# Order of conditioning slabs and weight slabs in the first up-projection of a two-block model kernel

### What is the reference?

```python
for li in range(DEPTH):                                     # DEPTH = 2
    mod = c_act @ w_ada[li] + b_ada[li]                     # [1, 6*1024]
    sh1, sc1, g1, sh2, sc2, g2 = jnp.split(mod[:, None, :], 6, axis=-1)
    mod_c = cc_act @ w_ada[li] + b_ada[li]                  # the same for the context
    ...
    x = x + g1 * merge(att, rec, four, w_out[li], dt)
    x = x + g2 * conv_ffn(modulate(rms_norm(x, norm2_w[li]), sh2, sc2),
                          w_up[li], conv_w[li], conv_b[li], w_down[li])
    ...

def conv_ffn(h, w_up, conv_w, conv_b, w_down):              # w_up [1024, 5632]
    u = h @ w_up
    up = jnp.pad(u, ((0, 0), (1, 1), (0, 0)))
    u = up[:, :-2] * conv_w[0] + up[:, 1:-1] * conv_w[1] + up[:, 2:] * conv_w[2] + conv_b
    gate, val = jnp.split(u, 2, axis=-1)
    return (jax.nn.silu(gate) * val) @ w_down
```

### Which lines change?

One list of counts differs. Before, one conditioning slab stood behind each of the weight slabs 0 to 19 of the first up-projection; after, two stand behind each of the weight slabs 0, 2, ..., 18, and none behind the others. With W for a weight slab and A for a conditioning slab, the order W A W A W A W A ... becomes W A A W W A A W ... The conditioning slabs, their order among themselves and all other stages stay.

```diff
         FILL = {"start": ([(0, n) for n in range(8)], [1] * 8),
                 ("w_in", 0): ([(0, n) for n in range(8, 18)], [1] * 10),
-                ("w_up", 0): ([(0, n) for n in range(20, 24)] + [(1, n) for n in (*range(8), *range(12, 20))], [1] * 20),
+                ("w_up", 0): ([(0, n) for n in range(20, 24)] + [(1, n) for n in (*range(8), *range(12, 20))], [2, 0] * 10),
                 ("w_in", 1): ([(1, n) for n in range(8, 12)], [0, 0, 1, 1, 1, 1]),
                 ("w_up", 1): ([(1, n) for n in range(20, 24)], [1] * 4)}
```

### What does the profiler show before the change?

One profiled execution on the slowest core, in us unless ns is written; L12 is line 12 of the kernel. 1 busy time (PEld: TensorE's weight loads), 2 busy tenths in 40 slices (PEclk: granted clock), 3 DMA queues, 4 the chain that ended last, 5 costly groups with the idle time before them and its releaser, 6 DMA issues.

```text
span 1954.7 us, 27524 instructions
## 1 busy us (share of the span) xinstructions
PE 1797.5 (92%) x11292; PEld 1498.2 (77%) x11292; DVE 1066.4 (55%) x1612; ACT 845.1 (43%) x1211; POOL 78.1 (4%) x135
## 2 busy tenths in 40 slices
PE   5999989699999999989898789987999899999999
PEld 3777766577777777877676678975999879889877
DVE  1333376745444454552637656766656655454475
ACT  2342443434323343344444445544433445565563
POOL 0000001200000000010000110001000000000010
PEclk9999987899999999999999889999999999999999
DMA  9653200024555442334220165544466555545562
GB/s 297 220 180 124 87 1 1 1 65 133 169 173 164 156 142 67 108 122 153 86 87 1 44 194 176 191 142 161 151 182 186 173 176 165 176 164 173 173 117 69
DMA packets 211595, 261.33 MB, mean 134 GB/s; under 512 B 4673, under 2 KB 173299, under 8 KB 211215
## 3 DMA queue, kind: packets, MB, share of 16 engines
q1 hardware_dynamic: 207850, 248.28, 39.2%
q0 software_dynamic: 3232, 11.15, 2.7%
q10 hardware_dynamic: 389, 0.15, 0.0%
HBM read 258.43 MB, written 1.12 MB: 133 GB/s over the span
## 4 chain that ended last, share of the span: by engine, by line
PE 71%; DVE 11%; DMA 6%; ACT 6%; issue 3%; SPq 1%; POOL 1%; DVEq 0%; ACTq 0%
PE acc L687 21%; PE acc L688 20%; PE acc L689 20%; DVE weights_low L1835 2%; DMA weights<-in_w_up_dram 2%; DMA weights<-in_w_in_dram 2%; ACT weights_high L1390 2%; DVE scratch L2022 2%; PE acc L728 2%; PE acc L940 2%; PE acc L1157 1%; PE acc L708 1%; SPq L1243 1%; DMA weights<-in_w_down_dram 1%; DVE small L2159 1%
## 5 line engine op out<-in xcount | busy, mean ns | idle before, releaser
L1835 DVE TENSOR_TENSOR weights_low<-weights,weights_high 128x2048 fp32r<-128x2048 f32 (+1 forms) x184 | 416.9, 2269 | 577.5 <-ACT weights_high L1390 577.4
L1390 ACT ACTIVATE weights_high<-weights 128x2048 fp32r<-128x2048 f32 (+1 forms) x184 | 348.5, 1897 | 643.5 <-DMA weights<-in_w_up_dram 190.6
L687 PE MATMUL acc<-normed_t_high,weights_high 128*128 128x256 f32 (+1 forms) x1824 | 581.6, 319 | 13.2 <-DVE weights_low L1835 12.2
L688 PE MATMUL acc<-normed_t_low,weights_high 128*128 128x256 f32 (+1 forms) x1824 | 567.6, 311 | 0.0
L689 PE MATMUL acc<-normed_t_high,weights_low 128*128 128x256 f32 (+1 forms) x1824 | 566.3, 310 | 0.0
L687 PEld LDWEIGHTS acc<-normed_t_high,weights_high 128*128 128x128 f32 x1824 | 349.0, 191 | 42.6 <-DVE weights_low L1835 14.3
L688 PEld LDWEIGHTS acc<-normed_t_low,weights_high 128*128 128x128 f32 x1824 | 346.6, 190 | 23.7 <-issue 4.3
L689 PEld LDWEIGHTS acc<-normed_t_high,weights_low 128*128 128x128 f32 x1824 | 346.5, 190 | 21.2
L687 PE MATMUL acc<-weights_high,normed_t_high 128*128 128x512 f32 (+1 forms) x792 | 315.0, 398 | 30.0 <-DVE normed_t_low L2191 24.6
L688 PE MATMUL acc<-weights_low,normed_t_high 128*128 128x512 f32 (+1 forms) x792 | 309.2, 390 | 0.0
L689 PE MATMUL acc<-weights_high,normed_t_low 128*128 128x512 f32 (+1 forms) x792 | 309.1, 390 | 0.0
(11 more groups left out here) (246 smaller groups left out, 1804.4 us busy)
## 6 DMA issues: line engine op xcount, KB each, us to landing
weights<-in_w_up_dram SPq DMA_DIRECT2D x44, 1024.0 KB, 7.2
weights<-in_attn_w_in_dram SPq DMA_DIRECT2D x40, 1024.0 KB, 5.1
weights<-in_w_ada_dram SPq DMA_DIRECT2D x38, 1024.0 KB, 5.4
weights<-in_conv_w_in_dram SPq DMA_DIRECT2D x32, 1024.0 KB, 5.7
weights<-in_w_in_dram SPq DMA_DIRECT2D x24, 1024.0 KB, 7.3
weights<-in_w_down_dram SPq DMA_DIRECT2D x20, 1024.0 KB, 5.0
arena<-in_w_ada_dram SPq DMA_DIRECT2D x8, 1024.0 KB, 9.6
weights<-in_w_out_dram SPq DMA_DIRECT2D x8, 1024.0 KB, 5.0
```

Source lines behind the costliest of these rows:

```text
L687: pe.matmul(o, ah, bh, start=start, stop=False)
L688: pe.matmul(o, ah, bl, start=False, stop=False)
L1390: act.activation(hi_slot(n)[:, 0:used], slot(n)[:, 0:used], ACT.Copy).then_inc(hi_in.sem, 1)
L1835: dve.tensor_tensor(slot(n, ring_lo)[:, 0:used], slot(n)[:, 0:used], hi_slot(n)[:, 0:used], ALU.subtract).then_inc(lo_in.sem, 1)
```

### What were the times without the change?

| | us |
|---|---|
| time, median of 3 (1948.16 to 1957.93) | 1951.24 |
| the profiled execution's own time | 1956.44 |
| its span in the profile | 1954.7 |
| TensorE matmuls busy (PE) | 1797.5 (92%) |
| VectorE busy (DVE) | 1066.4 (55%) |
| ScalarE busy (ACT) | 845.1 (43%) |

### What happened to the run time?

New time over old: 1.0437, so slower.

The changed kernel took 2039.38 us, median of four runs (2037.04 to 2045.71), against 1953.16 us before, median of four: 86 us more. The ratio estimated from all these runs is 1.0437, with a 95% interval of 1.0407 to 1.0468. The profiled execution is the longest of the four, 2045.71 us; its span is 2043.9 us.

A forecast was written before the change was run, and what follows sets the result against it. TensorE was taken to bound the first up-projection; ten exposed waits, 70 us, plus 14 us for the lower clock put the kernel 84 us above 1951, at 2035 us, with a range of 2012 to 2052.

The forecast's parts named there:

- Main cause: First up-projection: with three ring slots, ten weight slabs' loads can be issued only when TensorE has finished the previous weight slab.
- The exposed chain: Before weight slabs 1, 3, ..., 19: load, high part, low part and hand-overs, 9.9 us; 7.0 us exposed, ten times, 70 us.
- The load's time: Load of the weight slab behind each pair, first of a burst as conditioning loads are: 5.4 us, range 5.0 to 7.1.
- The clock: Behind each TensorE stall in the first up-projection: granted clock falls, adding 1.1 to 1.7 us a stall, 14 us in all.
- The stage's start in the kernel before: First up-projection's start: granted clock 0.85 then 0.72 over four busy microseconds, 1.1 us of work lost; basis for the clock term.
- Nothing pays back: Nothing offsets the stalls: the spreads stay, and the loads were hidden already; no saving counted.
- its two conditions: What the range 2012 to 2052 us rests on: the load may take 5.0 to 7.1 us, the clock may cost nothing.

### Why was the prediction right?

The prediction was 2035 us, 84 us above the kernel before, and slower with a chance of 0.95; the kernel took 2039.4 us, 86 us more than the 1953.2 us of the kernel before. The cause is the one predicted: with two conditioning slabs in a row, the load of the weight slab behind them can be issued only when TensorE has left the weight slab before them, and TensorE then stands idle until that slab is loaded and split, 65.8 us over ten such waits, with a lower clock behind each.

- Main cause. It was said that the second conditioning slab of a pair takes the third slot of the ring, so that the next weight slab's load is issued too late. This is shown: with the pair kept in its place but one of its two slabs loaded into memory outside the ring, the kernel took 1948.9 us, 0.9982 times the kernel before (0.9963 to 1.0001), and none of the ten waits was left.
- The exposed chain. It was put at 9.9 us (load 5.4, high part 1.9, low part 2.27, hand-overs 0.3) less 2.9 us of the pair, 7.0 us for each of ten. In one of the changed kernel's periods the chain took 10.1 us from the issue of the load to TensorE's start (load 5.7, parts 1.91 and 2.29, hand-overs 0.2), the pair 3.1 us, the wait 7.05 us. Over all ten the mean wait was 6.6 us: the longest, 7.9 us, lies behind a load of 6.5 us, the two shortest, 5.5 and 6.0 us, behind pairs with longer spreads. 70 us were forecast for this term and 65.8 measured.
- The load's time. 5.4 us was taken for it, the time of the conditioning loads, which were issued first in the kernel before; the weight slab's load, issued 1.03 us behind one of them, had a median of 7.2 us there, over all 44 loads of its tensor. In the changed kernel the ten loads that are issued first in their burst, all of weight slabs, landed after 5.0 to 6.5 us, 5.3 in the median, and the ten weight slabs' loads issued 1.03 us behind them after 7.2 to 8.5 us. So the place in the burst, and not the tensor, set the time. The Trainium skill says, in "DMA: Bandwidth & Descriptors", section "Queues, rings and completion order", that each DMA engine consumes the descriptors of a ring in order, though a later one may finish its write before an earlier one. The trace agrees with the first half, as in each of these ten bursts the load issued first landed first; no run here shows the second.
- The clock. It was said that TensorE would come out of each wait at a lower clock, for 1.1 to 1.7 us each, 14 us in all. The trace shows a granted clock of 0.50, 1.2 of 2.4 GHz, at the end of a wait of 6 us and for about 4 us of work behind it, and 2.0 us lost by the spacing of the matmuls. With the wait filled by 24 matmuls without use, the kernel took 2025.8 us, 13.6 us less than the changed kernel, and behind nine of the ten pairs the matmuls were fast again with the same traffic beside them. So this term is right in kind. Its size is open between 14 and 20 us: 13.6 us by the medians, with the clock kept up behind nine of the ten pairs, 18 us by what the stage lost beyond the waits, and 20 us by the spacing of the matmuls behind all ten. The stage's start in the kernel before, from which it was sized, had lost 1.1 us. The Trainium skill, "TensorE: Matmul & The Clock Gate", section "Part 1: The HAM clock gate (the "warmup" mystery)", says that this gate has two states, 1.2 and 2.4 GHz, and was measured at no setting between them. The trace agrees: windows stand at 0.50 or 1.00, and a value between, as 0.90, stands in a window in which the pace of the matmuls changes.
- Nothing pays back. It was said that all other work stays hidden or unchanged. The issues of loads give 8.4 us more for each pair in the stage, 84 us for ten, of the 86 us measured; nothing large is left for the rest of the kernel.

That the sum came so near is in part luck. The wait was put 4 us too high and the clock up to 6 us too low, so the increase came out 2 us low; the other 2 us between 2035 and 2039.4 come from the kernel before, taken at 1951 and measured at 1953. The range's lower end, 2012 us, is also not what its two conditions give: a load of 5.0 us and a clock that costs nothing make 66 us, 2017.

### What carries over to other kernels?

In a ring of n slots the load of an item can start only when the item n places before it has been read, so what hides a load, and what has to be done to the item before it can be used, is the work of the n - 1 items between. Items with little work for the engine (1.5 us against 11 us here) take a slot as a large one does; two of them in a row in a ring of three left 3 us of work to cover a chain of 10 us. Here small items that share a ring with large ones had to be spread singly among them (1953 us) or given a place of their own (1948.9 us), against 2039.4 us in pairs. An idle gap on TensorE should be priced with the clock behind it: in this kernel 6.6 us of waiting cost 8.4 us.

### What did the runs show of the hardware?

The price of the clock behind a gap was larger than the kernel before had suggested: after 6 us without a matmul, TensorE, at a granted clock of 0.50 for most of it, worked from 540.20 to 545.00 for what takes 2.8 us at full clock. It did not need a gap of that length. Where 24 filler matmuls without use had kept TensorE busy and left a wait of 2.46 us, the granted clock was 1.00 during the wait and 0.63 and 0.52 in the two windows of 2 us from its end, and the two steps behind it took 1.35 and 1.27 us where 0.69 us is the full pace. Behind filler waits of 0.34 to 1.32 us the granted clock stayed at 1.00, and only the first step was 0.1 us longer. No run has a wait between 1.32 and 2.46 us there, so where the loss sets in is not shown.

The time of a 1 MB load went by its place in the burst: of two loads of the same tensor issued 1.03 us apart, the first landed after 5.0 to 6.5 us and the second after 7.2 to 8.5 us, in all ten bursts.
